# Four LayerNorms and two RMS norms of a streamed two-block kernel: statistics kept during the matmul stage, work shared with GpSimd, and a three-unit first step

**Trace summary.** How to read it: one execution, slowest core, us unless ns; L and a number is a source line. 1 busy time by engine, 2 the same in 40 slices (tenths; PEclk the granted TensorE clock), 3 DMA queues, 4 the chain that set the end, 5 groups by cost and what they waited for, 6 DMA issues and landing times.

```text
span 1402.6 us, 29129 instructions
## 1 busy us (share of the span) xinstructions
PE 1323.1 (94%) x10517; PEld 1293.2 (92%) x10517; DVE 1001.0 (71%) x1756; ACT 780.1 (56%) x1143; POOL 45.2 (3%) x83
## 2 busy tenths in 40 slices
PE   6998999989999989989999979999899999999997
PEld 5997999979999979989999879999899988999997
DVE  7777763769887789779895577775456666777744
ACT  5867003367774354478773367763355455777632
POOL 0001000000001100000100000000000000000000
PEclk9989999989999999999999989999999999999998
DMA  6431002328788858738785435565535334465651
GB/s 237 144 118 48 0 0 91 135 83 293 271 281 294 303 183 281 243 130 284 273 296 188 132 99 188 185 204 181 179 123 179 116 100 133 151 198 186 211 179 46
DMA packets 65336, 244.40 MB, mean 174 GB/s; under 512 B 7264, under 2 KB 9600, under 8 KB 65280
## 3 DMA queue, kind: packets, MB, share of 16 engines
q1 hardware_dynamic: 54624, 204.70, 43.3%
q0 software_dynamic: 10656, 38.93, 8.3%
HBM read 242.56 MB, written 1.05 MB: 174 GB/s over the span
## 4 chain that ended last, share of the span: by engine, by line
PE 86%; DVE 7%; ACT 5%; issue 2%; DVEq 0%; DMA 0%; ACTq 0%; SPq 0%
PE ps L1371 23%; PE ps L1372 23%; PE ps L1373 23%; PE ps L1385 2%; DVE wlo L311 2%; PE ps L1511 2%; PE ps L1509 1%; PE ps L1386 1%; DVE tb L851 1%; PE ps L1608 1%; PE ps L1391 1%; ACT whi L304 1%; PE ps L1501 1%; PE ps L1654 1%; PE ps L1451 1%
## 5 line engine op out<-in xcount | busy, mean ns | idle before, releaser
L1371 PE MATMUL ps<-hhi,whi 128*128 128x258 f32 (+4 forms) x2064 | 591.9, 287 | 7.3 <-DVE ab L1239 2.7
L1372 PE MATMUL ps<-hlo,whi 128*128 128x258 f32 (+4 forms) x2064 | 588.1, 285 | 0.0
L1373 PE MATMUL ps<-hhi,wlo 128*128 128x258 f32 (+4 forms) x2064 | 587.1, 284 | 0.0
L304 ACT ACTIVATE whi<-raw 128x1024 fp32r<-128x1024 f32 (+1 forms) x360 | 400.0, 1112 | 283.2 <-PE ps L1373 261.5
L311 DVE TENSOR_TENSOR wlo<-raw,whi 128x1024 fp32r<-128x1024 f32 (+1 forms) x360 | 462.2, 1292 | 109.5 <-ACT whi L304 108.3
L1371 PEld LDWEIGHTS ps<-hhi,whi 128*128 128x128 f32 x2064 | 393.9, 191 | 8.6 <-issue 6.1
L1372 PEld LDWEIGHTS ps<-hlo,whi 128*128 128x128 f32 x2064 | 394.4, 191 | 0.5 <-issue 0.2
L1373 PEld LDWEIGHTS ps<-hhi,wlo 128*128 128x128 f32 x2064 | 394.8, 191 | 0.0
L1371 PE MATMUL ps<-ahi,whi 128*128 128x256 f32 (+2 forms) x768 | 216.0, 281 | 1.4 <-DVE alo L1152 1.4
L1372 PE MATMUL ps<-alo,whi 128*128 128x256 f32 (+2 forms) x768 | 216.3, 282 | 0.0
L1373 PE MATMUL ps<-ahi,wlo 128*128 128x256 f32 (+2 forms) x768 | 215.8, 281 | 0.0
(11 more groups left out here) (339 smaller groups left out, 1500.1 us busy)
## 6 DMA issues: line engine op xcount, KB each, us to landing
raw<-in_w_up SPq DMA_DIRECT2D x176, 512.0 KB, 4.1
raw<-in_w_down SPq DMA_DIRECT2D x64, 704.0 KB, 4.9
ring<-in_ada_w POOLq DMA_DIRECT2D x72, 512.0 KB, 4.7
raw<-in_w_mix SPq DMA_DIRECT2D x48, 512.0 KB, 3.6
raw<-in_w_a_in SPq DMA_DIRECT2D x32, 512.0 KB, 3.5
raw<-in_w_b_cx SPq DMA_DIRECT2D x16, 512.0 KB, 4.5
raw<-in_w_a_out SPq DMA_DIRECT2D x8, 512.0 KB, 3.4
raw<-in_w_b_gate SPq DMA_DIRECT2D x8, 512.0 KB, 4.4
```

What stands on the lines that cost most here:

```text
L304: nc.scalar.activation(whi[:, s, 0:blocks * P], raw[:, s, 0:blocks * P], ACT.Copy).then_inc(hi_split, 1)
L1371: nc.tensor.matmul(out, whi[:, s, w], rhi(k0 + k), start=first and k == 0, stop=False)
L1372: nc.tensor.matmul(out, whi[:, s, w], rlo(k0 + k), start=False, stop=False)
L1373: ins = nc.tensor.matmul(out, wlo[:, s, w], rhi(k0 + k), start=False, stop=last and k == blocks - 1)
```

**Old kernel.**

- time, median of 3 runs: 1408.35 us (1406.45 to 1409.08)
- profiled execution: 1404.34 us, span 1402.6 us
- TensorE busy: 94% of the span
- VectorE, ScalarE, GpSimd busy: 71%, 56%, 3%
- chain that ended last: PE 86%, DVE 7%, ACT 5%, issue 2%

**Task.**

```python
def layer_norm(x, g, b):
    mu = jnp.mean(xf, axis=-1, keepdims=True)
    var = jnp.mean(jnp.square(xf - mu), axis=-1, keepdims=True)
    y = (xf - mu) * lax.rsqrt(var + LN_EPS) * g + b
...
# first block, DEPTH = 2: mixer A is a gated delta net, mixer B a short convolution
    h = layer_norm(ALPHA * h + mix, ln_mix_g[i], ln_mix_b[i])
    h = layer_norm(ALPHA * h + conv_ffn(h, ...), ln_ffn_g[i], ln_ffn_b[i])
# second block
    h = modulate(rms_norm(x, ffn1_norm[l]), sh1, sc1)
    x = x + 0.5 * g1 * swiglu(h, ...)
    h = modulate(rms_norm(x, mix_norm[l]), sh2, sc2)
    ...                       # Fourier and latent attention mixing
    x = x + g2 * y
    h = modulate(rms_norm(x, ffn2_norm[l]), sh3, sc3)
    x = x + 0.5 * g3 * swiglu(h, ...)
return rms_norm(x, final_norm)
```

**Patch.** For norms 0 to 3 an approximate mean (the shift, four times the mean product of the first two tiles' sum) is taken early in the stage and subtracted from every tile: from the first two or three afterwards, from the others within the residual. The shifted tiles are summed and squared while the stage runs, on VectorE, ScalarE and, in a_out and b_out, GpSimd for the sums. After the stage the last tile's sum and square are added by one product each. What the shift missed (the rest) is subtracted from the tiles afterwards, three by VectorE and five by GpSimd; its square is taken from the variance. The last weight split before a norm moves behind it. For norms 5 and 7 seven squares go into a product ahead of the stage's last half unit, and the eighth square is multiplied directly, without being added to the sum. The root's table is loaded ahead of the stage's last work, and Silu's ahead of its first use. first_step takes three units in place of two for ln0, ln1, ln2 and rms1. The Silu of cb moves into a_out's stage. GpSimd's loads of the modulation weights are cut into pieces around its new work. The loops of these stages are unrolled.

```diff
-SUMS_AT = {i: i * KT for i in range(8)}
+SUMS_AT = {0: 0, 1: 7, 2: 14, 3: 21, 4: 28, 5: 36, 6: 43, 7: 51}
+POOL_SUMS = ("a_out", "b_out")
+LN_AHEAD = 3
+ADA_BEFORE_LN = (0, 38, 52, 72)
+LN_PHASES = ("a_out", "down0", "b_out", "down1")
+RAW_TILES = {"a_out": 3, "down0": 2, "b_out": 3, "down1": 2}
+SHIFT_TILES = 2
...
+            def pool_sums(i, name, n):
+                first = PH[name].first
+                for m in range(1, KT - 1):
+                    if m < RAW_TILES[name]:
+                        pool.wait_ge(tiles_read, SLOTS + first + m + 1)
+                    else:
+                        pool.wait_ge(xc_ready, i * KT + m + 1)
+                    if m == SHIFT_TILES:
+                        pool.wait_ge(mean_mm, 2 * i + 1)
+                    if m > 1:
+                        pool.wait_ge(sum_ready, SUMS_AT[i] + m)
+                    nc.gpsimd.tensor_tensor(sums[:, 0:n], xb[:, 0, 0:n] if m == 1 else sums[:, 0:n], xb[:, m, 0:n],
+                                            ALU.add).then_inc(sum_ready, 2 if m == 1 else 1)
+            def pool_rest(i, n):
+                pool.wait_ge(rest_ready, i + 1)
+                for m in range(LN_AHEAD, KT):
+                    if m == KT - 1:
+                        pool.wait_ge(sq_ready, i * KT + KT)
+                    nc.gpsimd.tensor_tensor(xb[:, m, 0:n], xb[:, m, 0:n], tb[:, 1, 0:n], ALU.subtract).then_inc(rest_taken, 1)
+            pool_sums(0, "a_out", N_A)
+            pool_rest(0, N_A)
...
+            def act_before_ln(i, name, n):
+                phase = PH[name]
+                per = 2 if phase.blocks == SLOT_BLOCKS else 1
+                t0, k, after = phase.first // SLOTS, phase.units // SLOTS, BLOCKS_AFTER[name]
+                if name != "a_out":
+                    mine(nc.scalar.activation(small[:, 314:315], eps_of(LN_EPS), ACT.Abs_reciprocal_sqrt))
+                def square(m):
+                    act.wait_ge(xc_ready, i * KT + m + 1)
+                    if m >= 2:
+                        act.wait_ge(sq_sum, i * (KT - 1) + max(2, m - 1))
+                    nc.scalar.activation(ab[:, m % 2, 0:n], xb[:, m, 0:n], ACT.Square).then_inc(sq_ready, 1)
+                done = 0
+                for u in range(phase.units):
+                    if u == phase.units - 1:
+                        square(KT - 1)
+                    split_hi(act, t0 + u // SLOTS + 1, u % SLOTS, phase.blocks if u // SLOTS < k - 1 else after)
+                    tiles = (u + 1) // per
+                    if name == "a_out" and u == SLOTS:
+                        act.wait_ge(ld_c, 16)
+                        nc.scalar.activation(cb[:], cb[:], ACT.Silu).then_inc(c_ready, 1)
+                        act.wait_ge(eps_ready, 1)
+                        mine(nc.scalar.activation(small[:, 314:315], eps_of(LN_EPS), ACT.Abs_reciprocal_sqrt))
+                    if u % per == per - 1 and tiles > RAW_TILES[name] and tiles < KT:
+                        while done < tiles:
+                            square(done)
+                            done += 1
+            def act_norm(i, n, eps, shift, version=None):
+                if i < 4:
+                    act.wait_ge(v_ready, i + 1)
+                    nc.scalar.activation(ab[:, 0, 0:n], tb[:, 0, 0:n], ACT.Abs_reciprocal_sqrt).then_inc(guess_ready, 1)
+                    if i in (0, 2):
+                        mine(nc.scalar.activation(small[:, 312:313], eps_of(eps), ACT.Silu))
+                else:
+                    act.wait_ge(var_mm, i + 1)
+                    nc.scalar.activation(ab[:, 0, 0:n], ps[5][:, 0:n], ACT.Abs_reciprocal_sqrt, bias=eps_of(eps)).then_inc(guess_ready, 1)
                 if version:
                     for m in range(KT):
                         act.wait_ge(y_ready, Y_AT[i] + m + 1)
                         nc.scalar.activation(hf[:, m, 0:n], xb[:, m, 0:n], ACT.Identity, bias=shift(m)).then_inc(hf_ready, 1)
...
+            def dve_residual(norm, name, n, off):
                 phase = PH[name]
                 per = 2 if phase.blocks == SLOT_BLOCKS else 1
+                t0, k, after, raw_tiles = phase.first // SLOTS, phase.units // SLOTS, BLOCKS_AFTER[name], RAW_TILES[name]
+                shift, squares = tb[:, 0, 0:n], sb[:, 0, 0:n]
+                x_of = lambda m: xb[:, m, 0:n]
+                h_of = lambda m: hf[:, m, off:off + n]
+                def lo_of(u):
+                    split_lo(dve, t0 + u // SLOTS + 1, u % SLOTS, phase.blocks if u // SLOTS < k - 1 else after)
+                def sum_up(m):
+                    if m == 0 or name in POOL_SUMS:
+                        return
+                    dve.wait_ge(tiles_read, SLOTS + phase.first + (m + 1) * per)
+                    if m > 1:
+                        dve.wait_ge(sum_ready, SUMS_AT[norm] + m)
+                    nc.vector.tensor_tensor(sums[:, 0:n], x_of(0) if m == 1 else sums[:, 0:n], x_of(m), ALU.add).then_inc(sum_ready, 2 if m == 1 else 1)
+                def square_up(m):
+                    dve.wait_ge(sq_ready, norm * KT + m + 1)
+                    if m > 1:
+                        dve.wait_ge(sq_sum, norm * (KT - 1) + m)
+                    if m:
+                        nc.vector.tensor_tensor(squares, ab[:, 0, 0:n] if m == 1 else squares, ab[:, m % 2, 0:n], ALU.add).then_inc(sq_sum, 2 if m == 1 else 1)
+                def centre_residual(m):
+                    step(nc.vector.scalar_tensor_tensor(h_of(m), h_of(m), ALPHA, shift, ALU.mult, ALU.subtract))
+                squared = 0
+                for m in range(KT):
+                    u = (m + 1) * per - 1
+                    if m == KT - 1 and per == 2:
+                        lo_of(u - 1)
+                    dve.wait_ge(unit_done, phase.first + u + 1)
+                    bank = ps[(u - per + 1) % SLOTS][:, 0:n]
+                    if m < raw_tiles:
+                        nc.vector.scalar_tensor_tensor(x_of(m), h_of(m), ALPHA, bank, ALU.mult, ALU.add).then_inc(tiles_read, per)
+                        if m < SHIFT_TILES:
+                            sum_up(m)
+                    else:
+                        nc.vector.tensor_tensor(x_of(m), h_of(m), bank, ALU.add).then_inc(xc_ready, 1)
+                        if m == KT - 1:
+                            break
+                        nc.vector.memset(small[:, 310:311], 0.0).then_inc(tiles_read, per)
+                        sum_up(m)
+                        centre_residual(m + 1)
+                    for j in range(u - per + 1, u + 1):
+                        lo_of(j)
+                        if name in ADA_AT:
+                            dve_ada(ADA_AT[name] + j, j % 2)
+                    if m == raw_tiles - 1:
+                        dve.wait_ge(mean_mm, 2 * norm + 1)
+                        step(nc.vector.tensor_scalar(shift, ps[4][:, 0:n], KT / SHIFT_TILES, None, ALU.mult))
+                        if m >= SHIFT_TILES:
+                            sum_up(m)
+                        for j in range(raw_tiles):
+                            if j == raw_tiles - 1:
+                                dve.wait_ge(sum_ready, SUMS_AT[norm] + raw_tiles)
+                            nc.vector.tensor_tensor(x_of(j), x_of(j), shift, ALU.subtract).then_inc(xc_ready, 1)
+                        centre_residual(m + 1)
+                    while m >= raw_tiles and squared <= m:
+                        square_up(squared)
+                        squared += 1
+                nc.vector.memset(small[:, 310:311], 0.0).then_inc(tiles_read, per)
+                return lambda: lo_of(phase.units - 1)
...
             def dve_norm(i, n, src, eps, gain, shift, version=None, dst=None, meanwhile=None):
+                v_, y_, t_ = tb[:, 0, 0:n], ab[:, 0, 0:n], sb[:, 0, 0:n]
+                dst = xb if dst is None else dst
+                def take_rest(m):
+                    mine(nc.vector.tensor_tensor(xb[:, m, 0:n], xb[:, m, 0:n], tb[:, 1, 0:n], ALU.subtract))
                 if i < 4:
-                    dve.wait_ge(mean_mm, i + 1)
-                    for m in range(KT):
-                        nc.vector.tensor_tensor(xb[:, m, 0:n], xb[:, m, 0:n], ps[4][:, 0:n], ALU.subtract).then_inc(xc_ready, 1)
-                if meanwhile:
-                    meanwhile()
+                    rest, rest2 = tb[:, 1, 0:n], sb[:, 1, 0:n]
+                    dve.wait_ge(mean_mm, 2 * i + 2)
+                    nc.vector.scalar_tensor_tensor(rest, v_, -RAW_TILES[LN_PHASES[i]] / KT, ps[4][:, 0:n], ALU.mult, ALU.add).then_inc(rest_ready, 1)
+                    dve.wait_ge(rest_ready, i + 1)
+                    step(nc.vector.tensor_tensor(rest2, rest, rest, ALU.mult))
+                    dve.wait_ge(var_mm, i + 1)
+                    nc.vector.scalar_tensor_tensor(v_, ps[5][:, 0:n], eps, rest2, ALU.add, ALU.subtract).then_inc(v_ready, 1)
+                    for m in range(LN_AHEAD):
+                        take_rest(m)
                 dve.wait_ge(guess_ready, i + 1)
```

(174 more changed lines are left out.)

36 lines of the change are left out of this document (12 added, 24 removed).

**Forecast.** The prediction took TensorE to bound the kernel. Gains of 22 us, less 5.6 us for added products and 2 us for VectorE's lateness, gave 14 us net: 1395 us, range 1388 to 1402.

**Outcome.** Run time stayed within half a per cent, down by 0.25%.

The changed kernel takes 1403.05 us (median of 11 runs, 1401.74 to 1405.10) against 1407.23 us for the kernel before (11 runs): a ratio of 0.9975, 95% interval 0.9966 to 0.9984. It is faster by a quarter of a per cent, where 1% was forecast.

The account below looks back on a forecast made before the run.

Parts of the forecast that it names:

- The gap's new chain: Behind a LayerNorm stage only the last tile's work is left, from its residual to first tile and rounding: about 6.4 us.
- the 7.1 booked for norm 0: Gap after a_out: 13.8 us of TensorE idle or on the norm's sums, from which the change takes off 7.1 us.
- GpSimd's five subtractions should stay ahead of the scaling: At the LayerNorms, GpSimd's five rest subtractions were expected to keep ahead of the tiles' scaling; no cost was given.
- its case for a slower kernel: GpSimd's slow operations slow VectorE, whose list overruns every LayerNorm stage by 4 to 5 us: about 1412 us; slower, chance 0.05.
- Norm 3: Gap after down1, 14.2 us before: 3.5 us less, with its modulation steps staying.
- The additions to the stages: Three products more inside each LayerNorm stage, 0.9 to 1.4 us per norm; with norms 5 and 7 some 5.6 us.
- The 2 us allowed for lateness in a_out and b_out: VectorE's list there is about 19.5 us for 20 us of products; 2 us allowed for its lateness at the last tile.
- The third unit: In first_step it fills TensorE's wait for rounded tiles and their rests: about 1 us each at norms 1, 2 and 5.
- Norms 5 and 7: They lose the table load behind the last square (1.28 us) and part of the sum: about 1 us each.
- The forecast's opening: TensorE bounds the kernel, its matmuls holding 86% of the chain, and stops only where a norm stands between two matmul stages.

**Why the direction was right and the size was not.**

**The outcome.** The change made the kernel faster, 1407.23 to 1403.05 us (ratio 0.9975), where 1395 us was forecast with a range of 1388 to 1402: the way was right, the time outside the range. Two costs of the new arrangement itself took back most of the gain. (1) GpSimd's five rest subtractions run beside VectorE's steps on the path out of each LayerNorm and double their length. With those subtractions done by VectorE, the kernel took 1395.24 us (ratio 0.9927). (2) In down0 the product of the seven squares' sum, placed ahead of the last half unit, makes TensorE wait for VectorE 2.1 us inside a stage that had no wait before, and in four of the five profiled executions that have it there the granted clock then drops. With that product behind the last half unit the kernel took 1396.95 us (ratio 0.9925). With both undone, and first_step's two-unit order too, it took 1391.07 us (ratio 0.9894).

**The gap's new chain: right in its steps, wrong in three sizes.** The forecast put 6.4 us between a LayerNorm stage's last product and the next first one: last residual, its product, rest, its square, variance, three subtractions at 0.43, three steps, first tile, rounding. (These terms as listed add up to 6.0 to 6.2 us, and 13.8 less 6.4 is 7.4, not the 7.1 booked for norm 0; both slips are small.) The trace after shows these steps and no others, but 8.2 to 8.5 us. The three subtractions took 2.2 us instead of 1.3, and the two steps behind the root 0.95 and 0.84 instead of 0.43 each. "GpSimd's five subtractions should stay ahead of the scaling" was the wrong question: they did stay ahead, and it was VectorE's operations beside them that paid. With GpSimd's subtractions cut to one column the same operations took 0.42 us each and the gaps fell by 1.7 to 2.1 us; with all of them on VectorE the gap behind down0 was 6.11 us. The prediction had named this effect, but only as its case for a slower kernel and with an overrun of the stage as its form.

**Norm 3 missed by another 1 us.** Its gap was forecast at 10.7 us (14.2 less 3.5) and measured at 13.63. About 2 us of the miss are GpSimd's, as at the other norms: with its subtractions cut to one column the gap was 11.56. What is left fits the weight split that the change moves behind the norm. VectorE's and ScalarE's rows there:

```profile
814.68 1.22 DVE L318 TENSOR_TENSOR wlo<-raw,whi 128x1024 fp32r<-128x1024 f32 x1
...
817.43 0.22 ACT L652 ACTIVATE hhi<-small 128x16 fp32r<-128x16 f32 x1 [2.10 <-DVE small L1302]
```

Behind the other LayerNorms that split comes after everything TensorE waits for. Here the second block's modulation constants, which the first rounded tile needs, come behind it (L1302, for which ScalarE waits), so its 1.22 us lie on the path. In the kernel before it ran while TensorE made the variance. This is read from the trace; no run undid it alone.

**The additions to the stages: the products right, the waits not.** Two or three more products per LayerNorm stage at 0.47 us were counted, 4.7 us in the four stages. The four stages grew by 12.0 us. Beyond the products there are the 2.1 us and 1.7 us of down0 and three waits of TensorE for GpSimd's sums, 0.7 and 0.9 us in a_out and 0.9 in b_out. The 2 us allowed for lateness in a_out and b_out were right in size but named VectorE. VectorE's list was added up for a_out and b_out only. In down0 it has to come to the square's addition through 6.4 us of work (two splits, two modulation products of 1.22 us, the residual, its sum, the next tile's shift and the addition itself), and the products beside it last 4.4 us. That is the sum that was left out. No run took the modulation products away; that they make VectorE late is read from its timeline, and in down1, which has none, the same product does not wait.

**The clock behind the gaps.** The forecast has no term for it. TensorE's first 6 us behind norm 1, before and after:

```profile
502.00:508.00 6.00, 6.00 (x30) 5.43 (x31) 6.00 (x15) 5.88 (x15) 0.00 (x0) 0.72 0.04 17
```

```profile
504.90:510.90 6.00, 5.98 (x27) 6.00 (x28) 6.00 (x15) 5.91 (x15) 0.00 (x0) 0.50 0.00 0
```

The granted clock is 0.50, the lower level of 1.2 GHz, in place of 0.72. By an estimate from these rows that is 1.3 us (6 x 0.22) of the 2.3 by which b_cx, b_gate and b_out grew. It differs between executions: with the old order in first_step's two-unit form, which leaves this stage and the idle time of 6.5 us ahead of it as they are, the clock there was 0.73 and the stage took 97.41 us, not 98.66.

**The third unit: a gain that was not there.** first_step's third unit was forecast to fill 1 us at each of norms 1, 2 and 5. With two units in place of three the stages behind them were 0.4, 0.2 and 0.0 us longer, and the kernel took 1400.52 us against 1402.70 with three, a difference inside the intervals. In the first 6 us of these steps TensorE is busy for 5.97 to 6.00 us (at a granted clock of 0.50, 0.61 and 0.72). With two units, in the kernel before, it was busy for 6.00 of 6 us behind norms 1 and 2 as well. There was no idle time to fill.

**Norms 5 and 7: one oversized, one undersized.** About 1 us each was forecast for the root's table loaded ahead and the last square multiplied directly. Norm 7 gave 0.6 us: before, the load of 1.28 us began at 1393.10, but the last addition and its product ran beside it until 1394.30, so most of it had cost nothing. Norm 5 gave 2.7 us: before, two weight splits of 2.36 us from 1010.27 stood ahead of the last square's addition, and the addition is gone. The stretch behind norm 5 gave another 2.5, of which the clock has a part. TensorE's first 6 us behind norm 5, before and after:

```profile
1017.30:1023.30 6.00, 5.96 (x29) 5.99 (x30) 5.29 (x14) 2.69 (x7) 0.00 (x0) 0.52 0.00 1
```

```profile
1018.90:1024.90 6.00, 5.97 (x37) 6.00 (x38) 6.00 (x15) 2.68 (x7) 0.00 (x0) 0.72 0.01 3
```

Behind a gap of 4.9 us in place of 7.6 TensorE makes 37 products in 6 us, not 29. From 1080 to 1090 us the granted clock is 1.00 as well, where it was 0.83. The Trainium skill, page "TensorE: Matmul & The Clock Gate", section "Part 1: The HAM clock gate (the "warmup" mystery)", says that the clock is set by how busy TensorE has been, at half or full rate. The rows agree: 0.52 is the lower level for nearly all of the 6 us, 0.72 a mean of the two.

**Left open.** first_step's new order, in which two units wait for both splits, delays the start: a_out's first product comes 1.5 to 3.3 us later in the four traces that have it than in the kernel before. With the old order back alone the time was 1402.70 us, the same within the interval. A gain of 1 us in up3 and down3 offsets part; whether anything is left is not settled. Nor is it settled why moving the squares' product gave 6 us in time where the trace shows under 4. The forecast's opening, that TensorE stops only at the norms, is not exact either (the kernel before has stops of 2.67 us at 827.9 and of 2.58 at 1078.9), but nothing in the sum rests on it.

**What to carry to other kernels.**

Work handed to GpSimd was not free here, because VectorE was at that moment running operations with both inputs in SBUF on the critical path (0.80 to 0.95 us each in place of 0.42); give GpSimd its share while VectorE reads PSUM or idles, or leave it out. Before a product is put inside a stage that TensorE bounds, add up the list of the engine it waits for over the very products that cover it (here 6.4 us against 4.4); placed after the last weight product, it lengthened the gap by 0.4 us instead of costing 2.1 and a drop of the clock. Work moved "behind the norm" must be behind what the next stage needs at every norm, not at most of them.

**What the runs showed of the hardware that was not expected.**

- VectorE's float32 operations of 128 x 260 with both inputs in SBUF took 0.80, 0.95 and 0.84 us on average (three lines) beside GpSimd's subtractions, and 0.42 without them. GpSimd's own took 0.92 us beside them.
- In these rows the engine that begins second is the slow one. A GpSimd addition of 0.88 us begins first, and VectorE's split of 1.22 us takes 1.66; a split begins first and keeps its 1.22, and the addition, 0.74 at its shortest, takes 1.58:

```profile
281.98 0.88 POOL L416 TENSOR_TENSOR sb<-sb,xb 128x262 f32<-128x262 f32 x1 [3.37 <-DVE xb L1136]
282.29 1.66 DVE L318 TENSOR_TENSOR wlo<-raw,whi 128x1024 fp32r<-128x1024 f32 x1
```

```profile
271.63 1.22 DVE L318 TENSOR_TENSOR wlo<-raw,whi 128x1024 fp32r<-128x1024 f32 x1
271.87 1.58 POOL L416 TENSOR_TENSOR sb<-xb 128x262 f32<-128x262 f32 x1 [2.32 <-DVE xb L1132]
```

- A wait of TensorE of 2.1 to 2.5 us at one place inside down0 was followed by the lower clock in four traces (0.52 for 3.5 us in one of them); after a wait of 2.0 us there a fifth kept 1.00. At the start of the kernel 3.2 us of idle time came before 0.50, and 2.5 us before 1.00.
